# Layer-norm head of a one-layer transformer kernel: where the table load, two of the normalisations and the meta rows stand

### Which function is being tuned?

```python
h = jnp.concatenate([jnp.broadcast_to(meta_tokens.astype(x.dtype)[None], (B, N_META, D_MODEL)), x], axis=1)
h = _layer_norm(h, ln_in_g, ln_in_b)
T = h.shape[1]                      # 16 + 512
...
    p = h @ w_in[l]                 # 1024 x N_IN
```

### What was edited?

ScalarE runs a one-column Identity activation behind its DMA issues and ahead of its first wait for a statistic. ScalarE normalises tiles 0 and 1, VectorE tiles 2 and 3. The statistics of the meta rows stand behind VectorE's chunk 1, their normalising behind chunk 2, their transposes behind chunk 3's products, their gain and bias before chunk 4, and their low part before chunk 5. TensorE computes half 1 of both blocks chunk by chunk, and then half 0 of block low[0] and half 0 of block low[1] in one run each.

```diff
--- before.py
+++ after.py
@@ -383,12 +383,10 @@
             return isinstance(j, int) and MR * j + n == MU * NE - 1
 
         def hi_turn(c):
-
-            return c + 1 if c < 3 else c + 2
+            return c + (1 if c < 5 else 2)
 
         def lo_turn(c):
-
-            return c + 1 if c < 2 else c + 2
+            return c + (1 if c < 5 else 2)
 
         def both_halves(t):
 
@@ -735,14 +733,16 @@
             for src, to, n in units[0]:
                 if n <= MH:
                     act.dma_start(unit3(raw, 0, 0)[:, :, to:to + n], src).then_inc(raw_loaded[0], 16)
-            for i in range(TT):
+            act.wait_ge(q["pool_step"], 1)
+            nc.scalar.activation(total2[:, 0:1], mhalf[:, 0:1], ACT.Identity)
+            for i in range(2):
                 act.wait_ge(q["shift_ready"], i + 1)
                 nc.scalar.activation(xn[:, i, :], xn[:, i, :], ACT.Identity, bias=shift0[:, i:i + 1], scale=rstd[:, i:i + 1]).then_inc(q["xn_ready"], 1)
             act.wait_ge(q["load_consts"], 16 * 2)
 
             split_hi(0)
             for c in range(KC):
-                if c == 3:
+                if c == 5:
                     act.wait_ge(q["affine_m"], 1)
                     nc.scalar.activation(hT_hi[:, :, 0:META], tmpM[:, :, :], ACT.Copy).then_inc(q["hi_x"], 1)
                 act.wait_ge(q["xt_done"], c + 1)
@@ -1175,17 +1175,11 @@
 
             pe.wait_ge(q["const_done"], 1)
             for i in range(TT):
-                pe.wait_ge(q["xn_ready"], i + 1)
+                pe.wait_ge(q["xn_ready"] if i < 2 else q["shift_ready"], i + 1)
                 for c in range(KC):
                     mm = nc.tensor.transpose(bank[c][:, i * P:(i + 1) * P], xn[:, i, c * P:(c + 1) * P], ident[:, :])
                     if i == TT - 1:
                         mm.then_inc(q["xt_done"], 1)
-            pe.wait_ge(q["xm_ready"], 1)
-            pe.wait_ge(q["hi_x"], 1)
-            for c in range(KC):
-                mm = nc.tensor.transpose(bank[0][:, c * META:(c + 1) * META], xm[0:META, c * P:(c + 1) * P], ident[0:META, 0:META])
-            mm.then_inc(q["xt_done"], 1)
-
             wh0, wl0 = has(0)
 
             def first_unit(pair, m, k, half):
@@ -1194,19 +1188,21 @@
                 return product(pair[:, 512 * half:512 * half + HALF], (wh0[:, k, m:m + P], wl0[:, k, m:m + P]),
                                (hT_hi[:, k, lo:lo + HALF], hT_lo[:, k, lo:lo + HALF]), k == 0, k == KC - 1)
 
-            for half in (1, 0):
-                for k in range(2):
-                    pe.wait_ge(q["lo_x"], 2 if half else 3)
-                    first_unit(low[0], 0, k, half)
-            for k in range(2, KC):
-                pe.wait_ge(q["lo_x"], lo_turn(k))
-                first_unit(low[0], 0, k, 0)
-                mm = first_unit(low[0], 0, k, 1)
-                if k == KC - 1:
-                    mm.then_inc(q["block_done"], 1)
+            for k in range(KC):
+                pe.wait_ge(q["lo_x"], lo_turn(max(k, 1)))
+                first_unit(low[0], 0, k, 1)
                 for kk in range(4) if k == 3 else (k,) if k > 3 else ():
-                    first_unit(low[1], R, kk, 0)
-                    mm = first_unit(low[1], R, kk, 1)
+                    first_unit(low[1], R, kk, 1)
+                if k == 3:
+                    pe.wait_ge(q["xm_ready"], 1)
+                    for c in range(KC):
+                        mm = nc.tensor.transpose(bank[0][:, c * META:(c + 1) * META], xm[0:META, c * P:(c + 1) * P], ident[0:META, 0:META])
+                    mm.then_inc(q["xt_done"], 1)
+            for k in range(KC):
+                mm = first_unit(low[0], 0, k, 0)
+            mm.then_inc(q["block_done"], 1)
+            for k in range(KC):
+                mm = first_unit(low[1], R, k, 0)
             mm.then_inc(q["side_done"], 1)
 
             def channel_unit(u, b):
@@ -1713,27 +1709,37 @@
                 dve.wait_ge(q["rstd_ready"], i + 1)
                 v.tensor_scalar(shift0[:, i:i + 1], mv[:, i, 0:1], rstd[:, i:i + 1], -1.0, ALU.mult, ALU.mult).then_inc(q["shift_ready"], 1)
 
-            for i, (x, n) in enumerate(tiles):
-                if i == TT:
-                    shift_in(TT - 1)
+            def row_stats(i):
+
+                x, n = tiles[i]
                 dve.wait_ge(x_loaded[i], 16)
                 for hh in range(2):
                     step(v.bn_stats(stats[0:n, i, hh, :], x[0:n, hh * 512:(hh + 1) * 512]))
                 step(v.bn_aggr(mv[0:n, i, :], stats[0:n, i, :, :].rearrange("p a b -> p (a b)")))
                 v.tensor_scalar(mv[0:n, i, 1:2], mv[0:n, i, 1:2], LN_EPS, None, ALU.add).then_inc(q["var_ready"], 1)
-                if 0 < i < TT:
+
+            for i in range(TT):
+                row_stats(i)
+                if 0 < i < 3:
                     shift_in(i - 1)
-            dve.wait_ge(q["rstd_ready"], TT + 1)
-            v.tensor_scalar(xm[:, :], xm[:, :], mv[0:META, TT, 0:1], rstd[0:META, TT:TT + 1], ALU.subtract, ALU.mult).then_inc(q["xm_ready"], 1)
+            for i in range(2, TT):
+                dve.wait_ge(q["rstd_ready"], i + 1)
+                v.tensor_scalar(xn[:, i, :], xn[:, i, :], mv[:, i, 0:1], rstd[:, i:i + 1], ALU.subtract, ALU.mult).then_inc(q["shift_ready"], 1)
             wide_c = lambda t: t[:, :].rearrange("p (c o) -> p c o", o=1).to_broadcast([P, KC, META])
             dve.wait_ge(q["load_consts"], 16 * 2)
             split_lo(0)
             for c in range(KC):
                 if c == 2:
+                    row_stats(TT)
+                if c == 3:
+                    dve.wait_ge(q["rstd_ready"], TT + 1)
+                    v.tensor_scalar(xm[:, :], xm[:, :], mv[0:META, TT, 0:1], rstd[0:META, TT:TT + 1], ALU.subtract, ALU.mult).then_inc(q["xm_ready"], 1)
+                if c == 4:
                     dve.wait_ge(q["xt_done"], KC + 1)
                     step(v.tensor_tensor(tmpM[:, :, :], bank[0][:, 0:KC * META].rearrange("p (c x) -> p c x", c=KC), wide_c(lng), ALU.mult))
                     v.tensor_tensor(tmpM[:, :, :], tmpM[:, :, :], wide_c(lnb), ALU.add).then_inc(q["affine_m"], 1)
-                    dve.wait_ge(q["hi_x"], 4)
+                if c == 5:
+                    dve.wait_ge(q["hi_x"], 6)
                     v.tensor_tensor(hT_lo[:, :, 0:META], tmpM[:, :, :], hT_hi[:, :, 0:META].bitcast(F32), ALU.subtract).then_inc(q["lo_x"], 1)
                 dve.wait_ge(q["hi_x"], hi_turn(c))
                 if c % 2:
```

### What did one profiled run look like?

One profiled execution on the slowest core, in us unless ns is written; L12 is line 12 of the kernel. 1 busy time (PEld: TensorE's weight loads), 2 busy tenths in 40 slices (PEclk: granted clock), 3 DMA queues, 4 the chain that ended last, 5 costly groups with the idle time before them and its releaser, 6 DMA issues. The chain is left out here.

```text
span 777.7 us, 10958 instructions
## 1 busy us (share of the span) xinstructions
PE 733.2 (94%) x4039; PEld 599.0 (77%) x4039; DVE 595.8 (77%) x830; ACT 428.8 (55%) x511; POOL 80.4 (10%) x120
## 2 busy tenths in 40 slices
PE   3899999999999999999999678999999999999995
PEld 3877999987777777878888556888888888888872
DVE  6977999796764445523766789899989889989988
ACT  5643343345555445742220515878777887888755
POOL 6010000000110000000001111111111211122002
PEclk9999999999999999999999969999999999999998
DMA  9665223420462111342279946999999999999163
GB/s 263 171 218 182 94 61 103 163 70 1 149 248 95 56 55 55 109 163 93 70 199 405 316 158 228 349 382 398 399 400 387 409 395 400 396 402 391 49 238 152
DMA packets 105106, 172.46 MB, mean 222 GB/s; under 512 B 20944, under 2 KB 41744, under 8 KB 104876
## 3 DMA queue, kind: packets, MB, share of 16 engines
q1 hardware_dynamic: 94928, 152.84, 55.3%
q0 software_dynamic: 4608, 12.92, 4.2%
q10 hardware_dynamic: 5532, 6.20, 2.5%
HBM read 161.58 MB, written 21.10 MB: 235 GB/s over the span
## 5 line engine op out<-in xcount | busy, mean ns | idle before, releaser
L2012 DVE TENSOR_TENSOR m_lo<-m_raw,m_hi 128x2048 fp32r<-128x2048 f32 x95 | 214.9, 2289 | 28.4 <-ACT m_hi L1005 27.9
L1005 ACT ACTIVATE m_hi<-m_raw 128x2048 fp32r<-128x2048 f32 x95 | 179.0, 1917 | 22.3 <-PE low L1148 21.8
L1146 PE MATMUL low<-m_hi,xe_hi 128*128 128x512 f32 x256 | 103.4, 404 | 1.1 <-DVE xe_lo L2088 0.6
L1148 PE MATMUL low<-m_hi,xe_lo 128*128 128x512 f32 x256 | 100.4, 392 | 0.0
L1147 PE MATMUL low<-m_lo,xe_hi 128*128 128x512 f32 x256 | 100.3, 392 | 0.0
L1146 PE MATMUL low<-hT_hi,w_hi 128*128 128x512 f32 (+1 forms) x240 | 94.4, 393 | 3.1 <-DVE hT_lo L1743 1.8
L1707 DVE TENSOR_TENSOR w_lo<-raw,w_hi 128x2048 fp32r<-128x2048 f32 x28 | 64.3, 2295 | 38.3 <-ACT w_hi L732 38.2
L1147 PE MATMUL low<-hT_lo,w_hi 128*128 128x512 f32 (+1 forms) x240 | 92.1, 384 | 0.0
L1148 PE MATMUL low<-hT_hi,w_lo 128*128 128x512 f32 (+1 forms) x240 | 91.5, 381 | 0.0
L732 ACT ACTIVATE w_hi<-raw 128x2048 fp32r<-128x2048 f32 x28 | 53.5, 1910 | 16.5 <-PE wide L1148 8.3
L1146 PEld LDWEIGHTS low<-m_hi,xe_hi 128*128 128x128 f32 x256 | 48.4, 189 | 14.3 <-DVE m_lo L2012 3.1
(11 more groups left out here) (412 smaller groups left out, 1401.6 us busy)
## 6 DMA issues: line engine op xcount, KB each, us to landing
m_raw<-in_w_gate SPq DMA_DIRECT2D x32, 1024.0 KB, 9.1
m_raw<-in_w_up SPq DMA_DIRECT2D x32, 1024.0 KB, 8.5
m_raw<-in_w_down SPq DMA_DIRECT2D x31, 1024.0 KB, 9.8
raw<-in_w_in SPq DMA_DIRECT2D x19, 1024.0 KB, 6.0
raw<-in_w_out SPq DMA_DIRECT2D x4, 1024.0 KB, 5.0
y<-y_dram SPq DMA_DIRECT2D x8, 512.0 KB, 6.4
table_dram<-table_row ACTq DMA_DIRECT2D x1, 2624.0 KB
strips<-table_dram SPq DMA_DIRECT2D x8, 264.0 KB, 4.2
```

What stands on the lines that cost most here:

```text
L1005: nc.scalar.activation(m_hi[n % MS][:, :], (m_spare if is_last(n, j) else m_raw[slot])[:, :], ACT.Copy).then_inc(q["m_hi_ready"], 1)
L1146: nc.tensor.matmul(outp, lh, rh, start=first, stop=False)
L1148: return nc.tensor.matmul(outp, ll, rh, start=False, stop=last)
L2012: v.tensor_tensor(m_lo[n % MS][:, :], (m_spare if is_last(n, j) else m_raw[n % MR])[:, :], m_hi[n % MS][:, :].bitcast(F32), ALU.subtract). ...
```

### How fast was the old version?

| | |
|---|---|
| Time, median of 3 runs | 781.41 us (780.54 to 782.89) |
| Profiled execution: its time, its span | 780.1 us, 777.7 us |
| TensorE (PE) busy | 733.2 us, 94% |
| VectorE (DVE) busy | 595.8 us, 77% |
| ScalarE (ACT) busy | 428.8 us, 55% |
| GpSimd (POOL) busy | 80.4 us, 10% |
| Longest waits of TensorE after 45 us | 7.1 us for VectorE (router), then 1.5, 1.5, 1.4 |

### Did it help?

The kernel now needs 0.98% more time.

The changed kernel takes 789.59 us, median of 4 runs (789.29 to 789.83), beside 781.40 us of the kernel before (median of 4, 780.54 to 782.89). The ratio is 1.0098, 95% interval 1.0081 to 1.0114: slower by 8.2 us by the medians. The profiled execution took 789.6 us with a span of 786.9 us. TensorE is busy for 735.8 us in place of 733.2.

The account below looks back on a forecast made before the run. TensorE was taken to set the time. Longer meta work, the chunk 4 wait and 6.5 us of held-back matmuls, less the vanished gap, put the next unit 5.9 us late: 787.2 us, range 784.2 to 789.8.

Parts of the forecast that it names:

- Table load at once, two tiles on VectorE: In the head, the first two parts of the change: move little; the small activation adds some 0.2 us before tile 0.
- Meta statistics and normalising in the chain of chunks: In the head, meta-row work that filled VectorE's waiting time now stands inside its chain of chunks: +2.6 us.
- VectorE waits about 4 us at chunk 4 for the transposes: Meta transposes issue behind 15 half-clock matmuls at chunk 3: 3.3 us plus 0.6, about 4 us more, some 0.5 covered.
- From the last chunk on, 54 matmuls at 0.12 us: End of the head on TensorE: 6 matmuls for the last chunk and 48 of half 0 make 6.5 us, to 41.5.
- The 1.24 us gap before the next unit goes: End of the head: the gap goes, since the first block ends 2.9 us earlier than the side block.
- What the head loses reaches the end almost whole: From head to kernel end: TensorE is busy in every stretch from 21 us, so the head's loss carries through.
- Half 0 kept back: In the head, TensorE keeps back half 0's 48 matmuls, so they remain after VectorE's last chunk, near 35 us.

### Why was the prediction right in direction and too small?

The forecast was 787.2 us, range 784.2 to 789.8. The 789.59 us measured lie just inside the upper end: the mechanism held, one term of the sum was too small by 2.3 us, and another by 0.5.

**Main cause.** The work on the 16 meta rows was moved behind chunks that TensorE was waiting for. Two moves back, statistics and normalising ahead of VectorE's first weight split and the meta transposes ahead of chunk 3's 15 matmuls, gave back the whole loss: 782.15 us beside 782.04 us of the kernel before, ratio 1.0003 (0.9990 to 1.0016), with everything else of the change left in. By the trace of the changed kernel, about 6.5 us of the head's added time are pauses of TensorE, 3.4 us are matmuls at a longer pace, mostly at a granted clock of 0.50, to which it fell within those pauses, and 1.4 us of an old gap are saved.

**Table load at once, two tiles on VectorE: said to move little. Right.** The table load stood behind ScalarE's three DMA issues both before and after (8.77 and 9.45 us). Its length was 1.28 us; the Trainium skill, ScalarE: Activation LUTs, section What ACT_TABLE_LOAD costs, gives 1283 ns, and this trace agrees. With these two parts alone the kernel took 782.05 us, ratio 1.0004. The freed ScalarE met the next limit at once, a wait of 1.48 us for the weights.

**Meta statistics and normalising in the chain of chunks, said to be +2.6 us. Right in the trace.** They take 1.39, 0.20, 0.14 and 0.80 us, between 20.97 and 24.61 us. With them moved back alone the next unit began 3.1 us sooner, 41.13 in place of 44.27 us; the time, 787.38 us, is lower than 789.59 us by a difference that the intervals do not separate.

**VectorE waits about 4 us at chunk 4 for the transposes, some 0.5 us of it covered. Right in the wait, wrong in the cover:** it waited 4.17 us, and nothing was covered, since it was done with chunk 3 at 26.06 us and the 15 matmuls ahead of the transposes began at 26.11 us. Its last chunk ended at 35.5 us where 35 was said. With the transposes moved ahead of the 15 matmuls alone, the kernel took 785.60 us, 4.0 us less.

**From the last chunk on, 54 matmuls at 0.12 us, 6.5 us in all. This is the term that failed.** It took 8.8 us (35.48 to 44.27), because TensorE came out of its last pause at half clock at 33.5 us and stayed there until 39.4 us. In that stretch 27 matmuls came not every 0.12 but every 0.22 us, 2.7 us in all. So three matmuls more than the 54 were still to do at 35.48 us (0.4 us), and 18 of the 57 were slow (1.8 us). The prediction had the half clock for the 15 matmuls behind the first pauses and left out that a further pause can bring it back. The changed kernel with its pauses filled by matmuls whose result nothing reads shows the term without it: from the end of VectorE's last chunk (35.98 us) to the next unit (42.73 us) it took 6.75 us. The kernel took 785.95 us, ratio 1.0049 (1.0025 to 1.0072), where the full change has 1.0098 (1.0081 to 1.0114): with more work on the same engine, the kernel was faster by some 3.8 us (0.49% of 782). The Trainium skill, TensorE: Matmul & The Clock Gate, section What's actually happening, says that the slow state is the default and that activity releases it; this run agrees, with a granted clock of 1.00 from 25 us to the next unit.

**The 1.24 us gap before the next unit goes. Right:** the next unit follows the last product with no gap, since the block that ScalarE must read out first is done earlier. The next unit was put at 41.6 us, 5.9 us late; it stood at 44.27 us, 8.6 us late.

**What the head loses reaches the end almost whole. Right:** 8.6 us at the next unit, 8.5 us at ScalarE's table load of the router stage, 8.2 us by the medians.

**Half 0 kept back: not the cause.** The prediction counted the 48 matmuls of half 0 as held back. That order costs nothing that these runs separate from noise when the meta part is early: with all work on the meta rows put back where it was and the new order of halves kept, the kernel took 782.11 us, ratio 1.0009 (0.9998 to 1.0020). The 48 matmuls stood in the sum because they could not fill TensorE's pauses: half 0 needs the meta part, which was ready at 31.65 us in place of 22.2 us. What the order costs while the meta part is late was not tried by itself.

### What carries over to other kernels?

A small piece of work that other work depends on (here 16 rows of 528) belongs in time in which its engine waits anyway, and its trip over another engine's queue must not stand behind that engine's long run of work: look at what stands ahead of it in each queue that it passes. Before a normalisation or a table load is moved, ask what ended the wait behind it; here that was DMA issue and DMA landing, and the move met them at once. And price the work behind a pause of TensorE at both of its clocks, not at the quick one.

### What was not expected of the hardware?

Half-clock stretches of TensorE were of unlike length for like work. Told by the matmuls, the one behind the first product's start lasted 3.0 us in the kernel before (21.1 to 24.1) and 3.0 us with the fillers (21.65 to 24.6), but 6.1 us with the first two parts alone (21.9 to 28.0), although TensorE's order there is that of the kernel before, and 8.4 us with the meta transposes alone moved ahead (21.0 to 29.4).

The length of a pause does not tell the clock behind it either. In the changed kernel the first six products, behind a wait of 3.66 us, came at full clock (every 0.12 us). The long stretch from 33.5 to 39.4 us began behind a pause of only 1.1 us; its granted clock had fallen at about 32.7 us, some 0.4 us into that pause, and the pause before it (2.1 us, with the meta transposes in it) had ended at 31.51 us.

The same wait of 0.81 us, which stands between 49 and 59 us, left the clock alone in four profiled executions (before, the full change, the first two parts alone, the pauses filled) and was followed by a half-clock stretch in the other four (meta rows back, the two single moves, both moves). What tells the cases apart was not tried, and as each kernel has one profiled execution, it may be chance.

Idle matmuls on the engine that sets the time can pay: 39 of them, 6.6 us of TensorE (2.10, 1.14, 1.14, 1.24 and 1.01 us), put in pauses, made the kernel about 3.8 us faster than without them.
